# One product of constants on TensorE behind the gate products of every four tokens, in the selection of stream X

### Which function is being tuned?

```python
s = jnp.einsum('thpd,hpkd->thpk', q, sub_keys)
s_top, i_top = lax.top_k(s, PEER_TOPK)
cand_s = s_top[:, :, 0, :, None] + s_top[:, :, 1, None, :]
cand_i = i_top[:, :, 0, :, None] * PEER_NKEYS + i_top[:, :, 1, None, :]
best_s, best_j = lax.top_k(cand_s.reshape(T, PEER_HEADS, -1), PEER_TOPK)
experts = jnp.take_along_axis(cand_i.reshape(T, PEER_HEADS, -1), best_j, axis=-1)
gates = jax.nn.softmax(best_s, axis=-1)
```

### Which lines change?

After the four gate products of a chunk, and after the signal that they are done, TensorE also multiplies a constant 128 x 128 matrix by 512 columns of constants, into bank 5. Nothing reads that bank in this stage.

```diff
@@ stage_select, gates(t, n) @@
                             last = pe.matmul(ps[:, n % 2, q * P:(q + 1) * P], hot_j[n % 3][:, q, :], hot_i[n % 3][:, q, :],
                                              start=True, stop=True)
                         last.then_inc(pe_b.sem, 1)
+                        pe_again(pe, 5, 1)
```

### What did one profiled run look like?

How to read it: one execution, slowest core, us unless ns; L and a number is a source line. 1 busy time by engine, 2 the same in 40 slices (tenths; PEclk the granted TensorE clock), 3 DMA queues, 4 the chain that set the end, 5 groups by cost and what they waited for, 6 DMA issues and landing times. The chain is left out here.

```text
span 5529.1 us, 68759 instructions
## 1 busy us (share of the span) xinstructions
PE 4768.5 (86%) x23090; PEld 3760.6 (68%) x23090; DVE 4286.6 (78%) x7460; ACT 1807.0 (33%) x3293; POOL 994.0 (18%) x714
## 2 busy tenths in 40 slices
PE   7887849898996669999999889889896659999998
PEld 3776728535764448888888648744674548888886
DVE  5466588677547879999999868768635989999997
ACT  2232321221233643333333321221122744444443
POOL 0000017300000003333333216400000002222221
PEclk9988969999997879999999989999998769999999
DMA  6432329602123569999999839612121259999996
GB/s 224 177 112 86 126 92 371 209 31 76 62 72 106 167 204 382 393 397 385 388 392 393 316 115 342 242 43 69 61 85 53 75 153 374 381 383 371 377 373 246
DMA packets 458293, 1230.39 MB, mean 223 GB/s; under 512 B 210227, under 2 KB 244308, under 8 KB 396950
## 3 DMA queue, kind: packets, MB, share of 16 engines
q1 hardware_dynamic: 355896, 613.96, 32.2%
q0 software_dynamic: 102240, 614.51, 28.2%
HBM read 1168.78 MB, written 59.51 MB: 222 GB/s over the span
## 5 line engine op out<-in xcount | busy, mean ns | idle before, releaser
L2630 POOL DMA_INDIRECT arena<-in_peer_uv,kept x448 | 638.3, 1425 | 3347.6 <-POOLq L2481 1944.7
L236 PE MATMUL psum<-v_ring_hi,w_parts 128*128 128x512 f32 x2560 | 837.2, 392 | 9.6 <-DVE v_lo L2736 9.6
L236 PE MATMUL psum<-h_hi,u_ring_hi 128*128 128x384 f32 (+1 forms) x2048 | 671.3, 328 | 35.1 <-DVE u_lo L2731 34.8
L236 PE MATMUL psum<-h_hi,u_lo 128*128 128x384 f32 (+1 forms) x2048 | 665.1, 325 | 0.0
L236 PE MATMUL psum<-h_lo,u_ring_hi 128*128 128x384 f32 (+1 forms) x2048 | 664.1, 324 | 0.0
L2771 DVE SCALAR_TENSOR_TENSOR arena<-arena 128x1024 f32<-128x1024 f32 x448 | 558.5, 1282 | 19.2
L2761 DVE CUSTOM_DVE_ANT_0 arena<-arena 128x1024 f32<-128x1024 f32 x448 | 536.1, 1219 | 35.3 <-DMA arena<-in_peer_uv,kept 34.3
L236 PEld LDWEIGHTS psum<-v_ring_hi,w_parts 128*128 128x128 f32 x2560 | 482.0, 188 | 106.4 <-DVE v_lo L2736 11.3
L236 PE MATMUL psum<-v_lo,w_parts 128*128 128x512 f32 x1280 | 502.3, 392 | 0.0
L236 PEld LDWEIGHTS psum<-h_hi,u_ring_hi 128*128 128x128 f32 x2048 | 386.1, 189 | 78.4 <-DVE u_lo L2731 37.5
L236 PEld LDWEIGHTS psum<-h_lo,u_ring_hi 128*128 128x128 f32 x2048 | 386.4, 189 | 5.6 <-issue 0.5
(11 more groups left out here) (393 smaller groups left out, 9597.5 us busy)
## 6 DMA issues: line engine op xcount, KB each, us to landing
kept<-in_mix SPq DMA_DIRECT2D x312, 512.0 KB, 3.5
kept<-in_peer_u SPq DMA_DIRECT2D x256, 512.0 KB, 6.7
kept<-in_peer_uv SPq DMA_DIRECT2D x256, 512.0 KB, 5.7
kept<-in_ada SPq DMA_DIRECT2D x96, 512.0 KB, 4.3
gate_scratch<-arena SPq DMA_DIRECT2D x11, 4096.0 KB, 21.1
arena<-gate_scratch SPq DMA_DIRECT2D x64, 384.0 KB, 5.7
arena<-gate_scratch SPq DMA_DIRECT2D x64, 320.0 KB, 8.7
spec_scratch<-arena POOLq DMA_DIRECT2D x4, 2048.0 KB, 10.6
```

The lines of the kernel that those rows point to most:

```text
L236: done = pe.matmul(out, lhs[x], rhs[y], start=first and j == 0, stop=last and j == 2)
L2630: pool.indirect_dma_start(rows[q % NBUF], None, peer_uv, bass.IndirectOffsetOnAxis(ap=at, axis=0))\
```

### How long did it take before?

| | before |
|---|---|
| time, median of 3 runs | 5533.78 us (5529.69 to 5550.47) |
| the profiled execution, time | 5530.9 us |
| its span | 5529.1 us |
| PE busy | 4768.5 us (86%) |
| PEld busy | 3760.6 us (68%) |
| DVE busy | 4286.6 us (78%) |
| ACT busy | 1807.0 us (33%) |
| POOL busy | 994.0 us (18%) |
| mean granted clock of PE | 0.928 |

### What was predicted before the run?

The prediction took VectorE to set the pace in the selection. Its terms, 5 us (layer 1) + 8 + 6 us (layer 0) = 19 us, less some 6 us taken back by waits, gave about +13 us: 5547 us, range 5530 to 5574 us.

### What happened to the run time?

The kernel needs nearly the same time, 0.2% more.

| | before | with the product |
|---|---|---|
| time, median of 20 runs | 5538.74 us (5525.11 to 5550.47) | 5548.91 us (5535.72 to 5560.36) |
| ratio | | 1.002, 95% interval 1.0011 to 1.0028 |
| span of the profiled execution | 5529.1 us | 5547.7 us |
| mean granted clock | 0.928 | 0.943 |

What follows compares the result with a forecast made beforehand.

Steps and rivals of the forecast that it cites:

- VectorE sets the pace, so no gain was to be had: Both layers' selection: VectorE is busy 67.95 of 70 us in layer 1, 39.55 of 42 us in layer 0; no work is removed.
- The clock rose as forecast: In the selection: the clock, 0.71 to 0.80 in two of three stretches, should rise because TensorE will hardly be idle.
- VectorE's stops come from the weights, not from slow gate products: Layer 0's selection: most of VectorE's 30.1 us of stops stem from late weights, which a busier TensorE doesn't bring sooner.
- the rival: Layer 0's selection: slow gate products cause VectorE's stops; a full clock could remove half of 30.1 us, giving about 5519 us.
- The price of a product: Each of the 176 added products costs TensorE 0.9 to 1.1 us, up to 1.7 us while the clock is low.
- A chunk was said to cost TensorE 2.1 us, 2.4 us with its share of the modulation pieces: TensorE's time per chunk of the selection with the product added: about 2.1 us, or about 2.4 us with modulation pieces.
- 8 us for the third tile: Layer 0's 42 us stretch: about 20 chunks add some 20 us against 11.7 us of TensorE idle time, so about 8 us appear.
- 3 us for each of the first two tiles: Layer 0's first two tiles: about 3 us lost in each, the rest of the added work falling into the waits for weights.
- 5 us for layer 1: Layer 1's selection: TensorE rises to about 70 of 70 us, VectorE needs 68; 5 us counted for comparisons coming back to back.
- The waits for weights take back 6 us: Layer 0's selection: added products fall into the waits for weights, which shorten and may take back some 6 of 19 us.

### Why was the prediction right, and which of its terms were off?

**The measured outcome and its cause.** The kernel went from 5538.7 to 5548.9 us. In layer 0's selection 6.7 us were lost (277.2 to 283.9 us), behind one wait in each of its three tiles: TensorE stops for 8 to 10 us for the weights of the last modulation piece, VectorE stops with it, and six chunks and the next tile's scores then have to be worked off with TensorE as the slowest engine, and at the lower clock at first. There, and in layer 0 almost only there, an added product lengthens the path. With the product left out from chunk 25 on (21 of 176 places) layer 0's selection took 277.9 us, as good as the 277.2 us before; with it in those 21 places alone, 282.0 us; with it everywhere, 283.9 us. With the wait itself removed, by moving one weight load ahead of a store, the product cost the selection 2.3 us instead of 6.7 us. The other 3.5 us of the measured 10.2 us are within its interval (6 to 16 us), and no run assigns them to a place: layer 1's selection took 0.9 us longer, but with the product in it it took 228.3 to 229.5 us in three kernels, and 228.6 to 228.8 us without.

**VectorE sets the pace, so no gain was to be had.** Right, but for the stretch behind each wait, where TensorE sets it (busy for 17.68 of 20 us, VectorE for 9.74 us), and for the third tile with the product in it. The clock rose as forecast, from 0.78 to 0.94 in layer 0's first tile up to its wait, and VectorE's work in those 73 us stayed the same, 69.91 and 69.62 us.

**VectorE's stops come from the weights, not from slow gate products.** Right, and the rival, by which a higher clock would have saved half of 30.1 us, falls: with one weight load moved ahead of a store, and no product, the stops for gate products shrank from 30.1 to 0.6 us, and the kernel took 5515.9 us.

**The price of a product.** Taken as 0.9 to 1.1 us, and 1.7 us at the low clock; measured 0.86 and 1.71 us from start to start.

**A chunk was said to cost TensorE 2.1 us, 2.4 us with its share of the modulation pieces.** This was too large. In the third tile after the change, from one modulation piece (L441) to the next (start, us, instructions of TensorE; L2190 is the gate products, L242 the added product):

```profile
1943.60 0.50 PE L441 MATMUL psum<-kept 128*128 128x2 f32 x4
...
1950.37 1.05 PE L2190 MATMUL psum<-arena 128*128 128x128 f32 x8
1951.26 1.02 PE L242 MATMUL psum<-kept 128*128 128x512 f32 x2
1952.12 0.50 PE L441 MATMUL psum<-kept 128*128 128x2 f32 x4
```

Four chunks and a piece take 8.52 us (1943.60 to 1952.12), so 2.13 us for each chunk, and a chunk alone 1.75 us (1950.37 to 1952.12). The prediction had added the lengths of whole groups (1.13 us for four gate products), but here the next group starts before the end of the one ahead of it: 0.89 us from start to start (1950.37 to 1951.26), for a length of 1.05 us.

**8 us for the third tile, since some 20 us of products would meet 11.7 us of idle time.** It lost 1.7 us, 1.1 of them behind its wait. The products added less busy time than their number times 1 us: from the tile's first modulation piece to its fifth, 16 chunks, TensorE was busy for 34.1 us instead of 24.4 us, 0.6 us for each product (its clock rose from 0.95 to 1.00, too). It had been idle for 8.6 of 32.9 us, so the stretch grew by 1.2 us, and TensorE had no idle time left. **3 us for each of the first two tiles:** 3.8 and 1.2 us, of the right size in all, but the place was not seen: not the tile as a whole, but its last six chunks. **5 us for layer 1, where TensorE was expected to be busy for about 70 of 70 us:** it was busy for 59.45 us, and 0.9 us were measured, within the scatter of that stage; it has no modulation pieces and no such wait.

**The waits for weights take back 6 us.** This step failed as a mechanism, though the idle time did shrink, from 27.2 to 24.4 us. From a tile's start to the end of its wait it took 73.3, 72.6 and 68.3 us with the product and 72.7, 73.8 and 67.7 us before, 214.1 us in all either way, and with the wait removed the first two tiles didn't grow either (82.0, 82.0 us without the product, 81.9, 81.6 us with it): in those two there was no loss for the waits to take back. Nor could a wait take back what is lost early in a tile: it ended 24.9 to 26.2 us after the start of the fourth modulation piece in every tile, with the product or without, since the load it waits for stands behind the store of the first 16 chunks. What the waits do is to pile up the chunks behind them. With the wait removed, the product cost layer 0 only 2.3 us (250.4 against 248.1 us), all of it in the third tile, instead of 6.7 us: the wait made it dearer, not cheaper.

**How much of it was luck.** That 5547 us lay so close to 5548.9 us was luck in part. The forecast was +13 us on 5533.8 us, the median of the first three runs; the measured change was +10.2 us on 5538.7 us, the median of twenty. Of the terms, 5 + 8 + 6 - 6 = 13 us, the traces show at most 0.9 + 1.7 + 5.0 + 0 = 7.6 us: three of four were off, and the errors partly cancelled.

### What carries over to other kernels?

Work that fills the idle time of an engine is free only where that engine isn't the one that the others wait for next; look behind each long stop, where the backlog is worked off, and not at the busy share of the stage. A higher granted clock is worth what the engine that sets the pace waits for TensorE, and here that was almost nothing: 1.5 us in the one stretch where a run showed a gain, the dense chunks of layer 0's third tile at a clock of 1.00 without the product, and there the product cost more. Where a trace shows an engine stopping for a load, see what stands ahead of that load in its queue: moving one load ahead of a store was worth 29 us of the selection, while the product that raised the clock cost 7.

### What did the runs show of the hardware that was not expected?

In the first tile, after 8.18 us of idle time, TensorE ran at half speed (the added product took 1.91 us), then at full speed (1.02 us for the second one), and after the next tile's scores, 2.32 us of idle time and one chunk's gate products (1.13 us) it fell back: the third added product took 1.84 us and the four gate products behind it 1.92 us, against 1.05 us at the end. So in the very stretch where TensorE set the pace the filling did not hold the clock: the granted clock was 0.77 there, against 0.82 in the same stretch of the kernel before, and 0.94 ahead of it. Why it fell back there, and not in the kernel before, no run shows. The profiled spans also varied by 19 us in parts of the program that were the same in all six kernels, more than the whole effect; the start times of the stage's own instructions were needed to see it.
